# Attention stage of a two-block transformer kernel: compressed-branch work moved ahead, last output products cut by unit, one scaling form and one subtraction changed

## What was changed

Four edits. The scores of the compressed branch are written by PE, and centred by DVE, before the loops over units instead of at their steps 0 and 1. The low part of the compressed values is made by DVE in step 1 instead of by POOL. The units with four pieces are scaled by four operations of 128 columns instead of one of 512. The products of the last two bursts lose their own places: the last but one is done by branch behind the transposes of unit 17 instead of whole ahead of them, and the last one unit by unit (12 matmuls of 128 columns for each of three units) instead of at once (12 matmuls of 384 columns).

```diff
--- before.py
+++ after.py
@@ -309,13 +309,12 @@
     linear("vc", 1)
     linear("qb.stat", 1)
     out.extend(("nsa", "S", n) for n in range(2))
+    linear("cmp.S", 2)
     n = len(NSA_UNITS)
     for w in range(n):
         if w + 2 < n:
             out.append(("nsa", "S", w + 2))
         out.append(("nsa", "T", w))
-        if w == 0:
-            linear("cmp.S", 2)
         if w == CMP_TRANSPOSED:
             linear("cmp.T", 1)
     linear("out1", 8)
@@ -1098,33 +1097,25 @@
                 query_heads_stat("qb", 5, 3)
                 group_scores(0)
                 group_scores(1)
-                pe.wait_ge(sem("bf16_consts"), 1)
+                compressed_scores()
                 pe.wait_ge(sem("nsa.values"), 2)
                 pe.wait_ge(sem("nsa.zeros"), 2)
                 for w in range(n + 3):
                     if w + 2 < n:
                         group_scores(w + 2)
-                    if w == n - 1:
-                        group_outputs(NSA_BURSTS[-2], (0, 1))
                     if w < n:
                         group_transposed(w)
-                    if w == n:
-                        compressed_outputs(NSA_BURSTS[-1])
-                    if w == 0:
-                        compressed_scores()
                     if w == CMP_TRANSPOSED:
                         compressed_transposed()
                     for burst in NSA_BURSTS:
                         end = burst.covered[-1]
-                        if burst in NSA_BURSTS[-2:]:
-                            if burst.last and w == n + 2:
-                                group_outputs(burst, (0, 1))
-                            continue
                         if burst.last and w == end + (3 if burst.whole else 2):
                             compressed_outputs(burst)
-                        if burst.whole and w == end + 3:
+                        if burst.by_unit and end - 2 <= w - 3 <= end:
+                            group_outputs(burst, (0, 1), w - 3 - (end - 2))
+                        elif burst.whole and w == end + 3:
                             group_outputs(burst, (0, 1))
-                        elif not burst.whole and end + 3 <= w <= end + 4:
+                        elif not burst.whole and not burst.by_unit and end + 3 <= w <= end + 4:
                             group_outputs(burst, (w - end - 3,))
 
             projected = (act_hi, act_lo)
@@ -2192,10 +2183,6 @@
             tt_(folded_rows, const("ident", 0, 64), const("ident", 64, 64), ALU.add).then_inc(sem("pool_step"), 1)
             pool.wait_ge(sem("pool_step"), 6)
             tt_(cmp_fold, folded_rows[:, 0:32], folded_rows[:, 32:64], ALU.add).then_inc(sem("pool_step"), 1)
-            low_parts(WEIGHTS_OF["b_in", 7] + 1)
-            pool.wait_ge(sem("nsa.high_compressed_values"), 1)
-            tt_(vbd_parts[1][0:96, :, :], vbd[0:96, :, :], vbd_parts[0][0:96, :, :].bitcast(F32), ALU.subtract)\
-                .then_inc(sem("nsa.compressed_values"), 1)
             low_parts(WEIGHTS_OF["s_val", 3] + 1)
 
             pool.wait_ge(sem("krope.rotated"), 1)
@@ -2809,10 +2796,6 @@
                 own_gates = gate_tok[:, u.tt, :].rearrange("p (h b) -> p h b", b=3)[:, f:f + one:2, 1:3]
                 pairs = inv.rearrange("p (h b) -> p h b", b=2)
                 settle(tt_(pairs, pairs, own_gates, ALU.mult))
-                if m == 4:
-                    both = probs[:, n % 3, :].rearrange("p (h k) -> p h k", h=m)
-                    tt_(both, both, bcast(inv, u.keys), ALU.mult).then_inc(sem("nsa.scaled"), 1)
-                    return
                 for i in range(m):
                     part = probs[:, n % 3, u.keys * i:u.keys * (i + 1)]
                     last = ts(part, part, inv[:, i:i + 1], ALU.mult)
@@ -2839,6 +2822,7 @@
             dve.wait_ge(sem("gates.exp"), 1)
             settle(ts(flat(gate_tok[:, :, :]), flat(gate_tok[:, :, :]), 1.0, ALU.add))
             settle(nc.vector.reciprocal(flat(gate_tok[:, :, :]), flat(gate_tok[:, :, :])))
+            compressed_centered()
             finished = [burst for burst in NSA_BURSTS if burst.last]
             for w in range(len(NSA_UNITS) + 4):
                 if 1 <= w < len(NSA_UNITS) - 1:
@@ -2846,7 +2830,8 @@
                 if w < len(NSA_UNITS):
                     group_scaled(w)
                 if w == 1:
-                    compressed_centered()
+                    dve.wait_ge(sem("nsa.high_compressed_values"), 1)
+                    low(vbd_parts[1][0:96, :, :], vbd[0:96, :, :], vbd_parts[0][0:96, :, :], "nsa.compressed_values")
                 if w == CMP_TRANSPOSED - 1:
                     compressed_scaled()
                 if 2 <= w < len(NSA_UNITS) + 2:
```

## The computation

```python
s = einsum('bqghd,bngd->bqghn', qb, k_cmp) * scale            # compressed: 15 keys
p_cmp = masked_softmax(s, cmp_end <= t)
o_cmp = einsum('bqghn,bngd->bqghd', p_cmp, v_cmp)
s = einsum('bqghd,bqgnkd->bqghnk', qb, kg) * scale            # selected blocks (here: all of them)
o_slc = einsum('bqghm,bqgmd->bqghd', masked_softmax(s, smask), vg)
s = einsum('bqghd,bkgd->bqghk', qb, kw) * scale               # window
o_win = einsum('bqghk,bkgd->bqghd', masked_softmax(s, wmask), vw)
o = o_cmp * gb[..., 0:1] + o_slc * gb[..., 1:2] + o_win * gb[..., 2:3]
x = x + concatenate([o, memory_attention(qm, mk, mv)]) @ w_out
```

## Where the time went without the edit

| what | value |
|---|---|
| median of 3 runs | 1049.06 us (1048.86 to 1050.67) |
| the profiled execution | 1048.86 us, span 1047.0 us |
| mean granted TensorE clock | 0.982 |
| PE, DVE, ACT, POOL busy | 989.5, 783.5, 610.1, 205.7 us |
| stage 392 to 452 us, slices of the windows view: PE busy | 46.04 us of 60 |
| same slices: DVE, ACT busy | 51.89, 38.27 us of 60 |

### Its profile

One profiled execution on the slowest core, in us unless ns is written; L12 is line 12 of the kernel. 1 busy time (PEld: TensorE's weight loads), 2 busy tenths in 40 slices (PEclk: granted clock), 3 DMA queues, 4 the chain that ended last, 5 costly groups with the idle time before them and its releaser, 6 DMA issues.

```text
span 1047.0 us, 17720 instructions
## 1 busy us (share of the span) xinstructions
PE 989.5 (95%) x6807; PEld 885.7 (85%) x6807; DVE 783.5 (75%) x1446; ACT 610.1 (58%) x1143; POOL 205.7 (20%) x109
## 2 busy tenths in 40 slices
PE   4999999999999996899999999999999999999986
PEld 4978888888889885788878888897798999999875
DVE  4888789876868768877987677666576788768775
ACT  5634557564645867645547455574565665545555
POOL 2953112122111001001212211222000000202151
PEclk9999999999999999999999999998998999999998
DMA  9481154555544440034455454521405354554601
GB/s 379 168 239 57 66 201 162 203 200 176 190 176 183 167 161 1 1 142 167 175 201 201 166 202 162 197 85 46 161 6 197 122 190 176 203 187 154 219 1 41
DMA packets 24995, 160.49 MB, mean 153 GB/s; under 512 B 2768, under 2 KB 5072, under 8 KB 6608
## 3 DMA queue, kind: packets, MB, share of 16 engines
q1 hardware_dynamic: 24048, 155.69, 41.1%
q10 hardware_dynamic: 864, 3.66, 0.9%
HBM read 157.86 MB, written 1.49 MB: 152 GB/s over the span
## 4 chain that ended last, share of the span: by engine, by line
PE 77%; DVE 14%; ACT 4%; issue 4%; DMA 1%; DVEq 0%; ACTq 0%
PE bank L758 73%; DVE split_lo L626 2%; PE obank L758 2%; PE bank L928 1%; ACT split_hi L618 1%; DVE tmp L2240 1%; DVE mlp_parts L2240 1%; DMA consts<-in_consts 1%; DVE x L2232 1%; DVE rowmax L2790 1%; ACT L1570 1%; DVE hidden_parts L2232 1%; DVE tmp L2232 1%; DVE act_parts L2232 1%; DVE probs L2236 0%
## 5 line engine op out<-in xcount | busy, mean ns | idle before, releaser
L618 ACT ACTIVATE split_hi<-ring 128x1024 fp32r<-128x1024 f32 (+1 forms) x280 | 290.0, 1049 | 117.4 <-PE bank L758 116.9
L758 PE MATMUL bank<-act_parts,split_hi 128*128 128x256 f32 (+1 forms) x1632 | 317.8, 293 | 23.0 <-DVE split_lo L626 13.4
L626 POOL TENSOR_TENSOR split_lo<-ring,split_hi 128x1024 fp32r<-128x1024 f32 (+1 forms) x74 | 180.6, 2450 | 704.0 <-ACT split_hi L618 703.9
L758 PEld LDWEIGHTS bank<-act_parts,split_hi 128*128 128x128 f32 x1632 | 256.4, 191 | 33.1 <-issue 24.2
L626 DVE TENSOR_TENSOR split_lo<-ring,split_hi 128x1024 fp32r<-128x1024 f32 (+1 forms) x206 | 250.7, 1227 | 41.0 <-ACT split_hi L618 40.3
L758 PE MATMUL bank<-hidden_parts,split_hi 128*128 128x512 f32 (+1 forms) x816 | 267.1, 379 | 5.5 <-DVE split_lo L626 2.5
L758 PE MATMUL bank<-act_parts,split_lo 128*128 128x256 f32 x880 | 247.8, 282 | 0.0
L758 PE MATMUL bank<-hidden_parts,split_lo 128*128 128x256 f32 x752 | 210.8, 280 | 0.0
L758 PEld LDWEIGHTS bank<-hidden_parts,split_hi 128*128 128x128 f32 x816 | 149.8, 189 | 37.5 <-DVE split_lo L626 3.1
L758 PE MATMUL bank<-mlp_parts,split_hi 128*128 128x512 f32 x512 | 178.8, 392 | 2.1 <-DVE mlp_parts L2240 2.1
L758 PEld LDWEIGHTS bank<-act_parts,split_lo 128*128 128x128 f32 x880 | 167.4, 190 | 0.0
(11 more groups left out here) (285 smaller groups left out, 1245.5 us busy)
## 6 DMA issues: line engine op xcount, KB each, us to landing
ring<-in_weights SPq DMA_DIRECT2D x141, 1024.0 KB, 4.8
ring<-in_weights SPq DMA_DIRECT2D x5, 768.0 KB, 4.3
shifted<-conv_rows SPq DMA_DIRECT2D x9, 142.0 KB, 4.4
x<-in_x ACTq DMA_DIRECT2D x1, 1024.0 KB, 7.8
y<-in_mem ACTq DMA_DIRECT2D x1, 1024.0 KB, 9.8
out<-x SPq DMA_DIRECT2D x4, 256.0 KB, 2.6
consts<-in_consts ACTq DMA_DIRECT2D x1, 933.0 KB, 13.1
ring<-in_weights SPq DMA_DIRECT2D x1, 512.0 KB, 3.5
```

What stands on the lines that cost most here:

```text
L618: nc.scalar.activation(split_hi[:, w % SPLIT, 0:n], src, ACT.Copy).then_inc(sem("high_parts"), 1)
L626: (nc.vector if engine == "vector" else nc.gpsimd).tensor_tensor(split_lo[:, w % SPLIT, 0:n], src, split_hi[:, w % SPLIT, 0:n].bitcast(F32 ...
L758: return nc.tensor.matmul(dst, lhsT, rhs, start=start, stop=stop)
```

## Measured

Run time went up by 0.66%.

The changed kernel took 1056.48 us (median of 9 runs, 1053.09 to 1060.74) beside 1049.99 us for the kernel before; the ratio is 1.0066, 95% interval 1.0047 to 1.0086, so about 6.9 us slower (the two medians differ by 6.5 us). Two of the 42 executions of the changed kernel, of 1114.0 and 4665.6 us, lie far from the others and are left out of every comparison. The prediction was 1052.6 us, at most 1054.8 us. The profiled execution took 1056.06 us, span 1054.3 us, at a mean granted clock of 0.981.

A forecast was written before the change was run, and what follows sets the result against it. DVE was taken to bound the unit loop from 392 to 447 us, ACT behind it at the start, PE the last 3 us. Start +1.4 and end +2.4 us sum to +3.8, some absorbed: 1052.6 us (1050.2 to 1054.8).

The forecast's parts named there:

- The end on PE: End of the attention: everything after unit 17's transposes is PE's; 36 narrow matmuls take 4.1 us against 2.37 us, +2.4 us.
- The projection gives nothing back: Projection behind the attention: it is PE-bound and recovers none of the end's +2.4 us.
- The start: Start of the loop over units: centring ahead saves about 0.7 us of DVE idle, but later scales make it +1.4 us.
- The count through ACT's queue: Start of the loop: ACT idles earlier, then has one unit more queued; unit 4's scale comes about 1.2 us later.
- the 0.1 us for a unit: Scaling in four pieces of 128 columns instead of one of 512: about 0.1 us more per unit, 0.2 us behind the wait.
- The low part that DVE took over: Low part of the compressed values on DVE at the start: estimated 0.9 us, mostly inside DVE's existing wait.
- Some of it will be absorbed in the middle: Middle of the loop, where PE and DVE alternate: some of the +3.8 us sum disappears, no size given.

## Looking back

### Why the prediction had the direction right and the size too small

The main cause of the measured loss is the new end of the attention, and in it the last burst of products cut into 36 narrow matmuls (128 columns) instead of 12 wide ones (384 columns). Put alone into the kernel before, the new end made that kernel slower by 0.42% (0.28 to 0.56%), 4.4 us of the 6.9 us. With only the last burst made whole again, the changed kernel's loss fell from 0.66% (0.47 to 0.86%) to 0.22% (0.11 to 0.33%). The three edits at the start (the compressed scores and their centring by DVE ahead of the loop over units, a low part moved from POOL to DVE, and four scalings for one) were measured by putting only the old end back into the changed kernel, and cost 0.27% (0.10 to 0.43%), 2.8 us; that this is less than the end's share is likely, but the two intervals overlap.

The kernel took 1056.5 us, 3.9 us more than the 1052.6 us forecast. Two steps of the prediction failed. It held the projection `out1` behind the attention to be fixed and put the whole end at 2.4 us; the projection grew by 1.3 us at the half clock, behind 2.7 us more ahead of it, and the end alone measured 4.4 us. And it added up the start to 1.4 us from steps that mostly did not happen, and the start cost 2.8 us. A further 0.9 us is the base: the forecast started from 1049.06 us, a median of 3 runs, and the 9 runs gave 1049.99 us.

- **The end on PE: right.** The prediction said that behind the transposes of unit 17, the last of the attention's 18 units of scores, everything is PE's own work, and that 36 matmuls of 128 columns take 4.1 us where 12 of 384 take 2.37 us, +2.4 us in all. The 4.1 us do not follow from the row that was named for them: there 12 narrow matmuls take 1.48 us, which makes 4.4 us for 36; measured, they are 0.11 us apart, 4.0 us. The profile shows 57 matmuls in one piece of 7.10 us, and 11.34 us from unit 16's transposes to the projection instead of 8.67 us: +2.67 us. With the last burst whole and everything else of the change kept, that stretch took 9.47 us. So 1.87 us of it are the narrow matmuls and 0.80 us the order. A narrow matmul has a third of the columns of a wide one and takes 0.11 us instead of 0.18 us. Twelve matmuls of only 2 columns take 1.47 us, 0.12 us each, so at this width the time does not follow the columns; what they have in common is that each loads 128 columns of weights of its own. The Trainium skill, page "TensorE: Matmul & The Clock Gate", section "LDWEIGHTS (loading the stationary operand)", puts such a load at its columns over 1.2 in ns, an estimate of 107 ns here. The 0.11 us between the starts agree.

- **"The projection gives nothing back": missed.** The projection was taken as fixed, and it grew by 1.30 us, 20.97 us for the same 112 matmuls. Its first 3.5 us ran at a granted clock of 0.59, that is mostly at 1.2 GHz, and in the kernel before at 1.00. The three kernels with the 36 narrow matmuls all show it (20.97, 20.98, 21.16 us), and the five without them do not (19.67 or 19.68 us), in one profile each. Why the clock falls there and not behind the shorter end can't be told from these runs; in both cases PE had idled for the same 1.43 us just before. In the kernel after the granted clock was already 0.79 over that idle time, and in the kernel before 1.00.

- **The start: +1.4 us was predicted, mostly from steps that did not happen.** In the changed kernel's profiled execution, with TensorE at full clock over the scores, the stretch before them grew by 1.31 us and the loop shrank by 0.68 us, +0.6 us in all. The prediction had no term for a change in the centring's own length. Its two multiplications took 2.13 us in the kernel before and 0.62 us in the kernel after: in the kernel before, they lay beside POOL's subtraction for an `out1` weight, which ends at 400.21 us, half a microsecond before they do. With that subtraction held off by one wait of POOL, and nothing else changed in the kernel before, they took 0.62 us. The change took away POOL's own wait for the compressed values, so that subtraction ran at 385.57 us instead of 397.84. This won 1.5 us in the centring, and cost 1.3 us ahead of the scores, where DVE's 0.25 us operation on the compressed keys lasted 1.82 us, until POOL was done at 387.93 us. With the low part of the compressed values put back on POOL, which then waits for it again before it takes the `out1` weights, that operation took 0.25 us again and the stretch ahead of the scores its old 9.24 us. Nothing in the prediction asked what POOL would do with the time that it was given.

- **The count through ACT's queue: wrong in sign.** The prediction let ACT idle earlier and then have one unit more of work in its queue, so that the scale of unit 4 would come 1.2 us later. Counted from the first scores it came 18.27 us after them instead of 19.35, 1.1 us earlier, as the centring had become 1.5 us shorter. ACT did idle earlier, for 3.14 us instead of 4.24. From there to unit 16 the loop took 0.4 us longer, 0.2 us for each of the two remaining units of four pieces (0.88 us for 0.69): double the 0.1 us for a unit that the prediction assumed. The low part that DVE took over lasted 0.95 us, 0.9 us in the prediction, and is not on the chain of work that ended last.

- **The half clock on the scores: not foreseen.** With the centring first, DVE has nothing else to do while PE writes the compressed scores, so a slow PE shows there at once: DVE waited 1.79 us for twelve matmuls that took 2.72 instead of 1.49 us. In the profiled execution with the old end and the new start, 13.7 us at half clock lay there, the first scaling came 10.8 us after the first scores instead of 7.5 in the changed kernel, and everything from the gates to the end of `out1` took 4.58 us longer than in the kernel before, as much as with the whole change (4.60 us). Of 40 executions of the changed kernel, the 17 with a mean granted clock of 0.977 or less took 1060.0 us in the median and the 23 others 1055.0 us; of 25 of the kernel before, the four with such a clock took 1051.4 to 1051.6 us, about 1.4 us over the others. That the changed kernel's executions at the lower clock lose at the same place is inferred from the profile of the kernel with the old end; none of them was profiled.

- **"Some of it will be absorbed in the middle": it was not.** The prediction expected a part of its sum to vanish where PE and DVE alternate. With the new end alone the loop took 53.60 us, before 53.59, and nothing behind took its 4 us back.

The wait of DVE behind POOL is in three rows: a 32-column operation of 1.82 us, two multiplications of 2.13 us, and, with the subtraction back on POOL, a 24-column operation of 3.85 us across two subtractions of POOL. The Trainium skill, page "SBUF — State Buffer", section "Who interferes with whom", says that DVE and GpSimd share one pair of ports, that a DVE instruction with two inputs in SBUF contends with a GpSimd instruction that reads SBUF, and that the second to start waits until the first is done. The trace agrees: the first two have both inputs in SBUF, and each ends when POOL's instruction does, give or take its own length. The third goes further than one wait: POOL's second subtraction started after DVE's operation had, and DVE waited for that too.

With the old end and POOL held until the last burst, the new start measured 1.0009 (0.9997 to 1.0021), and the kernel before with POOL held 1.0004 (0.9994 to 1.0013). So no part of the change was seen to make the kernel faster.

### What to carry to other kernels

Cutting a product by unit to start it sooner pays only if the engine would otherwise idle: count the work that stands behind the last input on that engine, and price a narrow matmul by its weight load, not its columns. When an edit takes a wait from a side engine, look for what it will do next and beside which operations of the busy engine that will fall; and before a duration of DVE is used in a sum, check whether POOL was running beside it.

### What the runs showed of the hardware

- A DVE operation of 24 columns, 0.18 us by itself, lasted 3.85 us beside two POOL subtractions of 1.80 and 2.34 us that followed each other: it did not get in between them.
- The same 112 matmuls took 19.67 or 19.68 us at full clock and 20.97 to 21.16 us where they began in a stretch at half clock, in three kernels of three with 36 narrow matmuls ahead of them and in none of the five others.
- The compressed scores met 13.7 us at half clock in the profile of the kernel with the new start and the old end, and the full clock in that of the changed kernel (1.00 from 391.1 to 405 us). Their twelve matmuls of 32 columns took 2.72 us in the one and 1.49 us in the other.
